# Expert stage of a hybrid layer step: one weight row per column group, partial sums added in a selecting matmul, and the gate copy ahead of the partial-sum copy

## The chip, the cores and the metric

The kernel runs on one core of one Trainium2 chip. The metric is the device time of the whole kernel in microseconds. Three runs of the kernel before are known, and one of them was profiled.

## The reference

One layer for 1024 prompt tokens and 8 sample tokens, width 1024, float32. First a mixer (a gated linear recurrence and a state-space part that share one input projection, then one output projection), then a mixture of experts, each followed by a residual and a layer norm. The change concerns the experts only:

```python
# 4 groups of 8 experts; a token takes the best group, then its 2 best experts
hb = jax.nn.silu(xb @ w_gate[e]) * (xb @ w_up[e])   # (1024 -> 512)
y  = hb @ w_down[e]                                 # (512 -> 1024)
# summed over a token's two experts with the gate weights
```

There are 32 experts; each has three weights of 2 MB (gate, up, down), 6.29 MB together. 1032 tokens times two experts make 2064 rows.

## The kernel before

**Stages.** Adaptive modulation and layer norm, the input projection, the convolutions and scans, the output projection with the router (up to about 910 us in the profile), a short stretch in which VectorE and TensorE work out which token goes to which expert, the expert stage (924 to 1570 us), and the final sum and layer norm.

**Units.** The rows of one expert are cut into units of 32 tokens (`CAP`), and units run in the order of the experts; here there are 82. A loop over pairs of units (`Fori(1, pairs)`) has the same body on each engine. The 32 tokens of a unit lie on the 128 partitions as four quarters of 256 features (`QW` is 4): partition 32*q + r holds quarter q of token r. An indirect DMA on POOL's queue gathers them (L1745), another one scatters the results (L1753).

**Weights.** The buffer `ring` has three parts of 12288 floats a partition (gate 4096, up 4096, down 4096): part 0 is `wcur`, from which TensorE reads, and two slots into which SP's queue loads the next experts (`load_gate_up` L1621, `load_down` L1627). The last DMA of an expert's three to land lets SP raise `we_here` (L1643). When a unit is the first of a new expert, ScalarE copies the gate weights from the slot to `wcur` in four chunks (`gate_copy`, L1908), VectorE the up weights in four chunks (`up_copy`, L2439) and the down weights in one (`down_copy`, L2449). Chunk q may be copied as soon as the last unit of the old expert has finished its quarter q. A slot's next load waits for these copies. Whether a unit is the first of an expert is read from the table `ctl` at run time, and the copies stand in an `If`.

**One unit on TensorE.** `x_turn` (L2078): two transposes of the gathered 128x256 tile, of its even and its odd columns. `gate_up` (L2090): for each quarter q and each half c, the 32-column input tile against 256 weight columns, four at a time, one per 32-column group of the array: groups 0 and 1 take the two halves of the gate output, 2 and 3 those of the up output. All eight steps add up in bank 3 of PSUM. ScalarE copies the bank to `hb` (`hb_out`, L1888). `h_turn` (L2099): two transposes of `hb` into bank 4, so that the hidden features lie on partitions. Then `half_tanh` on ScalarE (L1893) and two products on VectorE (`h_out`, L2410 and L2414) make silu(gate) * up as `hT`. `down` (L2108): four steps of four matmuls of 256 columns into bank 6, which ScalarE copies out (`y_out`, L1898).

**The order.** Each engine's order is written out by hand, with waits on semaphores. TensorE's body for unit u is h_turn(u), gate_up(u+1), x_turn(u+2), down(u). VectorE's is h_out(u), up_copy(u+2), x_out(u+2), the two index copies, down_copy(u+1). ScalarE's is

```python
half_tanh(j * 2 + b)
hb_out(j * 2 + (b + 1))
gate_copy(j * 2 + (b + 2), j * 2 + (b + 1))
y_out(j * 2 + b, j, b)
```

`hb_out(u)` waits until gate_up(u) is complete. `h_turn(u)` waits for `hb_out(u)`, and `gate_up(u)` for each chunk of the gate and the up copy. SP's order for expert x is: wait for the landing of x, raise `we_here`, wait for the down copy of x-1 and issue the down load of x+1, wait for the gate and up copies of x and issue the gate and up loads of x+2.

Of the kernel before, what the change touches and what calls it, by code (L numbers as in the profile page):

```python
# [23 lines left out]
I32 = mybir.dt.int32  # L24
U32 = mybir.dt.uint32
ALU = mybir.AluOpType
# [3 lines left out]
P = 128  # L30
# [13 lines left out]
NE = 32  # L44
NG = 4
EG = NE // NG
FF = 512
# [31 lines left out]
def build_step(nc, x_prompt, x_sample, c_prompt, c_sample, state_lru_conv, state_lru_h, state_ssd_conv,  # L79
# [7 lines left out]
    def sb(name, shape, dt=F32, scope=None):  # L87
        return (scope or ctx).enter_context(nc.sbuf_tensor(name, shape, dt))
# [4 lines left out]
    with ctx:  # L93
# [1299 lines left out]
        gsm = sb("gsm", [P, 12, NTT])  # L1393
        rowidx = sb("rowidx", [P, P])
        slot_step = sb("slot_step", [P, NE])
        lane = sb("lane", [P, 2])
# [52 lines left out]
        yo = [at3(R1 + 512 + DQ * b, DQ) for b in range(2)]  # L1449
        FH = FF // 2  # L1450
        hb, xT = at3(R1 + 1024, FH), at2(11264, 2, P)
        hT, hth, h1 = [at3(R1 + 1280 + 128 * i, 2, 2 * CAP) for i in range(3)]
        idxT, idxS = [at3(R1 + 1664 + NBLK * i, NBLK).bitcast(I32) for i in range(2)]
        ctl = at3(R1 + 1664 + 2 * NBLK, 3 * NBLK + 2 * NE + 1).bitcast(I32)

# [115 lines left out]
        with nc.Block() as block:  # L1571
            @block.sync
            def _(sp):
# [51 lines left out]
                def load_down(x):  # L1625
                    s = SLOTS - x % SLOTS if x else 0
                    sp.dma_start(ring[:, SLOT * s + 8192:SLOT * s + 12288].rearrange("p (c n) -> p c n", c=FF // P),  # L1627
                                 w_down[0, x].rearrange("(c p) n -> p c n", p=P)).then_inc(we_loaded[s], 16)

# [63 lines left out]
            def _(gp):  # L1693
# [7 lines left out]
                step(gp.memset(slot_step[:, :], float(SLOT)))  # L1701
                step(gp.memset(slot_step[:, 0::2], -float(SLOT)))
                gp.tensor_copy(lane[:, 0:1], lane_int[:, 0:1]).then_inc(gpsimd_once, 1)

# [67 lines left out]
            def _(act):  # L1772
# [109 lines left out]

                half = PS[:, 4, 0:2 * P].rearrange("p (c m r) -> p c m r", c=2, m=2)

                def hb_out(u):
                    act.wait_ge(gu_mm, u * QW + QW)
                    act.wait_ge(hT_mm, u)
                    act.activation(hb, PS[:, 3, 0:FH], ACT.Copy).then_inc(hb_ready, 1)  # L1888

# [25 lines left out]
                act.wait_ge(we_here, 1)  # L1915
                act.sem_inc(gate_copied, QW)
                hb_out(0)
                gate_copy(1, 0)
                for u in range(2):
                    half_tanh(u)  # L1920
                    hb_out(u + 1)
                    gate_copy(u + 2, u + 1)
                    y_out(u, 0, u)
                with act.Fori(1, pairs) as j:
                    for b in range(2):
                        half_tanh(j * 2 + b)
                        hb_out(j * 2 + (b + 1))
                        gate_copy(j * 2 + (b + 2), j * 2 + (b + 1))
                        y_out(j * 2 + b, j, b)
# [23 lines left out]
            def _(pe):  # L1953
# [127 lines left out]
                def gate_up(u):  # L2081
                    pe.wait_ge(xT_ready, u + 1)
                    pe.wait_ge(hb_ready, u)
                    for q in range(QW):
                        pe.wait_ge(gate_copied, u * QW + (q + 1))
                        pe.wait_ge(up_copied, u * QW + (q + 1))
                        for c in range(2):
                            for g in range(4):
                                w = 4096 * (g // 2) + 1024 * q + 512 * c + FH * (g % 2)
                                mm = pe.matmul(PS[32 * g:32 * g + 32, 3, 0:FH], xT[:, c, CAP * q:CAP * q + CAP],  # L2090
                                               wcur[:, w:w + FH], start=(q == 0 and c == 0),
                                               stop=(q == QW - 1 and c == 1))
                        mm.then_inc(gu_mm, 1)

                def h_turn(u):
                    pe.wait_ge(hb_ready, u + 1)
                    pe.wait_ge(hT_ready, u)
                    for c in range(2):
                        mm = pe.transpose(PS[:, 4, P * c:P * c + P], hb[:, P * c:P * c + P], ident[:, :])  # L2099
                    mm.then_inc(hT_mm, 1)  # L2100

                def down(u):
                    pe.wait_ge(hT_ready, u + 1)
                    pe.wait_ge(down_copied, u + 1)
                    pe.wait_ge(yo_ready, u)
                    for c in range(FF // P):
                        for g in range(4):
                            mm = pe.matmul(PS[32 * g:32 * g + 32, 6, 0:DQ], hT[:, c % 2, CAP * (c // 2):CAP * (c // 2) + CAP],  # L2108
                                           wcur[:, 8192 + 1024 * c + DQ * g:8192 + 1024 * c + DQ * g + DQ],
                                           start=(c == 0), stop=(c == FF // P - 1))  # L2110
                    mm.then_inc(down_mm, 1)
# [41 lines left out]
            def _(ve):  # L2153
# [246 lines left out]

                half = PS[:, 4, 0:2 * P].rearrange("p (c m r) -> p c m r", c=2, m=2)

# [158 lines left out]
```

## Time and profile before

| | us |
|---|---|
| median of three runs | 1647.62 |
| lowest and highest | 1646.49, 1650.44 |
| the profiled execution's own time | 1646.49 |
| its span in the profile | 1644.9 |
| PE, DVE, ACT, POOL busy | 1400.3, 956.0, 555.8, 298.0 |
| HBM read and written | 324.15 MB, 45.73 MB |

The span goes from the first to the last instruction that the profile holds; 1.6 us of the execution's time lie around it. PE is the matmul part of TensorE and PEld its weight loads, DVE is VectorE, ACT ScalarE, POOL GpSimd, SP the queue that issues most DMAs. Matmuls are pipelined, so PE busy does not mean PE at its peak. Where two records of a matmul stand for one matmul of the program, float32 is done in two passes.

### The profile page before, as it was taken

Reading aid. Unit: us, or ns where it says so; the run is one execution under the profiler, and the core shown is the slowest. Engines: PE = TensorE matmul, PEld = TensorE weight load, DVE = VectorE, ACT = ScalarE, POOL = GpSimd, SP = SyncE. Lnnn points to the kernel's source line nnn. Section 1 sums busy time; section 2 is a strip of 40 time slices with the busy share of each in tenths; the row PEclk is TensorE's granted clock in tenths of the full one; section 3 lists DMA queues with packets and bytes.
Section 4 is the critical chain, followed back from the end, with each engine's and each line's share of the span. In section 5 each row is a group of like instructions: output and inputs, shape, how many; then the busy total and the mean of one; then the engine's idle time right before and its main releaser. Section 6 shows DMA issues by size and latency. Waiting matters only on the chain.

```text
span 1644.9 us, 36956 instructions
## 1 busy us (share of the span) xinstructions
PE 1400.3 (85%) x13487; PEld 1033.7 (63%) x13487; DVE 956.0 (58%) x1693; ACT 555.8 (34%) x849; POOL 298.0 (18%) x315
## 2 busy tenths in 40 slices
PE   4799999979999995999993799899879898957672
PEld 4688989978888884885882555455435554524330
DVE  6755545668889996976776533424432424334349
ACT  3322224326665656422221133323422223233210
POOL 4000002110000001000000233334332433323300
PEclk8999999999999997999996899999989999977786
DMA  9666216443444328523328696929995949999852
GB/s 283 215 232 235 78 53 212 139 139 115 141 133 128 106 94 287 171 77 93 103 77 348 243 378 231 409 101 370 377 406 204 409 157 371 379 355 403 338 205 105
DMA packets 169600, 366.06 MB, mean 223 GB/s; under 512 B 16040, under 2 KB 94944, under 8 KB 166328
## 3 DMA queue, kind: packets, MB, share of 16 engines
q1 hardware_dynamic: 150472, 308.19, 51.2%
q0 software_dynamic: 18480, 54.80, 9.6%
q10 hardware_dynamic: 576, 2.10, 0.4%
q8 instruction: 46, 0.75, 0.2%
q14 instruction: 26, 0.21, 0.0%
HBM read 324.15 MB, written 45.73 MB: 225 GB/s over the span
## 4 chain that ended last, share of the span: by engine, by line
PE 35%; DMA 9%; DVE 7%; issue 4%; DVEq 2%; ACT 2%; SPq 2%; ACTq 1%; POOLq 0%
PE PS L2090 13%; PE PS L1965 9%; DMA ring<-in_w_down_dram 8%; PE PS L2108 5%; PE PS L2144 1%; DVE ring L2449 1%; ACT ring L1908 1%; PE PS L2078 1%; PE PS L2099 1%; PE PS L1996 1%; PE PS L2031 1%; SPq L1601 1%; PE PS L1988 1%; DVEq L2429 1%; DVEq L2425 0%
## 5 line engine op out<-in xcount | busy, mean ns | idle before, releaser
L886 PE MATMUL PS<-big 128*128 128x352 f32 x2592 | 433.7, 327 | 1.6 <-DVE big L1140 1.6
L886 PEld LDWEIGHTS PS<-big 128*128 128x128 f32 x2592 | 422.3, 190 | 10.4 <-issue 6.7
L2090 PE MATMUL PS<-ring,arena 128*32 128x256 f32 x5248 | 336.4, 407 | 92.0 <-ACT ring L1908 80.5
L2090 PEld LDWEIGHTS PS<-ring,arena 128*32 128x32 f32 x5248 | 182.5, 117 | 222.4 <-ACT ring L1908 105.6
L1745 POOL DMA_INDIRECT lower<-v_d,icur x84 | 105.2, 1253 | 356.3 <-DVE icur L2418 345.2
L2108 PE MATMUL PS<-ring,lower 128*32 128x256 f32 x2624 | 158.7, 382 | 1.0 <-DVE lower L2414 1.0
L1908 ACT ACTIVATE ring<-ring 128x1024 f32 x124 | 120.8, 1045 | 86.5 <-SPq L1643 47.5
L2439 DVE COPY ring<-ring 128x1024 f32 x124 | 77.5, 688 | 122.3 <-SPq L1643 78.5
L1888 ACT ACTIVATE lower<-PS 128x256 f32<-128x256 f32 x82 | 31.4, 383 | 285.3 <-PE PS L2090 285.3
L1753 POOL DMA_INDIRECT f_d<-lower,scur x82 | 112.6, 1374 | 80.5 <-ACT lower L1898 47.7
L2108 PEld LDWEIGHTS PS<-ring,lower 128*32 128x32 f32 x2624 | 77.7, 109 | 52.7 <-DVE lower L2414 1.2
L2449 DVE COPY ring<-ring 128x4096 f32 x31 | 71.2, 2297 | 50.7 <-issue 31.3
L2406 DVE COPY arena<-PS 128x256 f32<-128x256 f32 x82 | 34.6, 422 | 112.6 <-PE PS L2078 112.6
L1965 PE MATMUL PS<-low 128*128 128x512 f32 x256 | 82.3, 403 | 14.8 <-DVE big L2166 12.6
L2410 DVE SCALAR_TENSOR_TENSOR lower<-lower,PS 128x128 f32<-128x128 f32 x82 | 23.3, 285 | 122.3 <-ACT lower L1893 110.2
L1965 PE MATMUL PS<-big,low 128*128 128x512 f32 x256 | 80.1, 395 | 0.0
L1965 PE MATMUL PS<-low,big 128*128 128x512 f32 x256 | 79.8, 393 | 0.0
L1898 ACT ACTIVATE lower<-PS 128x256 f32<-128x256 f32 x82 | 30.8, 375 | 102.1 <-PE PS L2108 102.1
L1965 PEld LDWEIGHTS PS<-low 128*128 128x128 f32 x256 | 47.1, 191 | 24.8 <-issue 16.2
L1101 DVE TENSOR_TENSOR big<-arena,big 128x1024 fp32r<-128x1024 f32 x20 | 24.5, 1225 | 60.9 <-ACT big L671 60.8
L1965 PEld LDWEIGHTS PS<-low,big 128*128 128x128 f32 x256 | 48.6, 190 | 10.7
L1965 PEld LDWEIGHTS PS<-big,low 128*128 128x128 f32 x256 | 48.6, 190 | 10.7
(426 smaller groups left out, 1819.6 us busy)
## 6 DMA issues: line engine op xcount, KB each, us to landing
ring<-in_w_gate_dram SPq DMA_DIRECT2D x32, 2048.0 KB, 7.5
ring<-in_w_up_dram SPq DMA_DIRECT2D x32, 2048.0 KB, 12.7
ring<-in_w_down_dram SPq DMA_DIRECT2D x32, 2048.0 KB, 20.0
arena<-in_w_ada_dram SPq DMA_DIRECT2D x16, 1024.0 KB, 5.1
arena<-in_w_in_dram SPq DMA_DIRECT2D x20, 512.0 KB
upper<-in_w_ada_dram SPq DMA_DIRECT2D x8, 1024.0 KB, 11.7
upper<-in_w_in_dram SPq DMA_DIRECT2D x16, 512.0 KB
arena<-acs_d SPq DMA_DIRECT2D x8, 1024.0 KB, 4.8
```

Of the source, the lines that this page charges most:

```text
L886: mm = pe.matmul(PS[:, 3 * b + a, 0:CH], wss[b][:, i, k, :], us[:, j, k, a * CH:(a + 1) * CH], start=(k == 0 and (i, j) == PARTS[0]), stop ...
L1745: gp.indirect_dma_start(xg[b], None, v_q, bass.IndirectOffsetOnAxis(ap=icur[b][:, :], axis=0), bounds_check=QW * (SEQ + DEC) - 1, oob_is_e ...
L1753: gp.indirect_dma_start(f_q, bass.IndirectOffsetOnAxis(ap=scur[b][:, :], axis=0), yo[b], None, bounds_check=QW * 2 * (SEQ + DEC) - 1, oob_ ...
L1888: act.activation(hb, PS[:, 3, 0:FH], ACT.Copy).then_inc(hb_ready, 1)
L1898: act.activation(yo[b], PS[:, 6, 0:DQ], ACT.Copy).then_inc(yo_ready, 1)
L1908: act.activation(wcur[:, 1024 * q:1024 * q + 1024], ring[:, bass.ds(w + 1024 * q, 1024)], ACT.Copy).then_inc(gate_copied, 1)
L1965: mm = pe.matmul(PS[:, bank + n, :], (yh[h % 2], yl3[h % 3])[a][:, k, :], (WH, WL)[b][i][:, 512 * n:512 * n + 512], start=(k == 0 and (a, ...
L2090: mm = pe.matmul(PS[32 * g:32 * g + 32, 3, 0:FH], xT[:, c, CAP * q:CAP * q + CAP], wcur[:, w:w + FH], start=(q == 0 and c == 0), stop=(q = ...
L2108: mm = pe.matmul(PS[32 * g:32 * g + 32, 6, 0:DQ], hT[:, c % 2, CAP * (c // 2):CAP * (c // 2) + CAP], wcur[:, 8192 + 1024 * c + DQ * g:8192 ...
L2406: ve.tensor_copy(xT, PS[:, 0, 0:2 * P].rearrange("p (c t) -> p c t", c=2)).then_inc(xT_ready, 1)
L2439: ve.tensor_copy(wcur[:, 4096 + 1024 * q:5120 + 1024 * q], ring[:, bass.ds(w + (4096 + 1024 * q), 1024)]).then_inc(up_copied, 1)
L2449: ve.tensor_copy(wcur[:, 8192:12288], ring[:, bass.ds(w + 8192, 4096)]).then_inc(down_copied, 1)
```

## The change

- In `gate_up` each of the four column groups now takes a full weight row of 512 columns: groups 0 and 1 the gate weights of half c = 0 and c = 1, groups 2 and 3 the up weights of c = 0 and c = 1. The two halves of the contraction therefore stay in separate groups of partitions as partial sums. There are 16 matmuls of 512 columns a unit where there were 32 of 256.
- `hb` holds 128x512 partial sums where it held 128x256 sums, and `hb_out` copies the whole bank.
- `h_turn` now adds the two partial sums as it turns them: four matmuls with every fourth column of `hb` as the stationary operand and a new 128x64 matrix `pick` of ones and zeros as the moving one. `pick` is made once from the identity on POOL.
- The hidden features come out in another order (4*p + c in place of 128*c + p), and `load_down` loads the down weights in that order, so that a partition's four rows are one contiguous piece of 16 KB in place of four of 4 KB.
- On ScalarE `gate_copy` now stands ahead of `hb_out`.
- Buffers behind `hb` move by 256 floats.

```diff
+        pick = sb("pick", [P, 2, CAP])
...
-        FH = FF // 2
-        hb, xT = at3(R1 + 1024, FH), at2(11264, 2, P)
-        hT, hth, h1 = [at3(R1 + 1280 + 128 * i, 2, 2 * CAP) for i in range(3)]
+        hb, xT = at3(R1 + 1024, FF), at2(11264, 2, P)
+        hT, hth, h1 = [at3(R1 + 1536 + 128 * i, FF // P, CAP) for i in range(3)]
...
                 def load_down(x):
                     s = SLOTS - x % SLOTS if x else 0
-                    sp.dma_start(ring[:, SLOT * s + 8192:SLOT * s + 12288].rearrange("p (c n) -> p c n", c=FF // P),
-                                 w_down[0, x].rearrange("(c p) n -> p c n", p=P)).then_inc(we_loaded[s], 16)
+                    sp.dma_start(ring[:, SLOT * s + 8192:SLOT * s + 12288],
+                                 w_down[0, x].rearrange("(p c) n -> p (c n)", p=P)).then_inc(we_loaded[s], 16)
...
+                four = ident[:, :].rearrange("p (m j r) -> p m j r", m=2, j=2)
+                step(gp.tensor_tensor(pick[:, :, :], four[:, :, 0, :], four[:, :, 1, :], ALU.add))
...
-                half = PS[:, 4, 0:2 * P].rearrange("p (c m r) -> p c m r", c=2, m=2)
+                half = PS[:, 4, 0:2 * CAP * (FF // P)].rearrange("p (c m r) -> p c m r", m=2, r=CAP)
...
-                    act.activation(hb, PS[:, 3, 0:FH], ACT.Copy).then_inc(hb_ready, 1)
+                    act.activation(hb, PS[:, 3, :], ACT.Copy).then_inc(hb_ready, 1)
...
                 with act.Fori(1, pairs) as j:
                     for b in range(2):
                         half_tanh(j * 2 + b)
+                        gate_copy(j * 2 + (b + 2), j * 2 + (b + 1))
                         hb_out(j * 2 + (b + 1))
-                        gate_copy(j * 2 + (b + 2), j * 2 + (b + 1))
                         y_out(j * 2 + b, j, b)
...
-                        for c in range(2):
-                            for g in range(4):
-                                w = 4096 * (g // 2) + 1024 * q + 512 * c + FH * (g % 2)
-                                mm = pe.matmul(PS[32 * g:32 * g + 32, 3, 0:FH], xT[:, c, CAP * q:CAP * q + CAP],
-                                               wcur[:, w:w + FH], start=(q == 0 and c == 0),
-                                               stop=(q == QW - 1 and c == 1))
+                        for g in range(4):
+                            part, c = g // 2, g % 2
+                            mm = pe.matmul(PS[32 * g:32 * g + 32, 3, :], xT[:, c, CAP * q:CAP * q + CAP],
+                                           wcur[:, 4096 * part + 1024 * q + 512 * c:4096 * part + 1024 * q + 512 * c + FF],
+                                           start=(q == 0), stop=(q == QW - 1))
...
-                    for c in range(2):
-                        mm = pe.transpose(PS[:, 4, P * c:P * c + P], hb[:, P * c:P * c + P], ident[:, :])
+                    for c in range(FF // P):
+                        mm = pe.matmul(PS[:, 4, 2 * CAP * c:2 * CAP * c + 2 * CAP], hb[:, c::FF // P],
+                                       pick[:, :, :].rearrange("p m r -> p (m r)"), start=True, stop=True)
...
-                            mm = pe.matmul(PS[32 * g:32 * g + 32, 6, 0:DQ], hT[:, c % 2, CAP * (c // 2):CAP * (c // 2) + CAP],
+                            mm = pe.matmul(PS[32 * g:32 * g + 32, 6, 0:DQ], hT[:, c, :],
```

## Rows read from the trace of the kernel before

**Rows 1.** The page: the span in 40 slices, and the chain by line.
```profile
PE   4799999979999995999993799899879898957672
...
DMA  9666216443444328523328696929995949999852
...
PE PS L2090 13%; PE PS L1965 9%; DMA ring<-in_w_down_dram 8%; PE PS L2108 5%; PE PS L2144 1%; DVE ring L2449 1%; ACT ring L1908 1%; PE PS L2078 1%; PE PS L2099 1%; PE PS L1996 1%; PE PS L2031 1%; SPq L1601 1%; PE PS L1988 1%; DVEq L2429 1%; DVEq L2425 0%
```
**Rows 2.** Five stretches, L2090 alone: length, PE and PEld busy (records), clock, DMA share, GB/s.
```profile
924.00:1105.50 181.50, 101.70 (x1664) 54.77 (x1664) 0.98 0.71 276
1105.50:1266.50 161.00, 86.37 (x1344) 46.49 (x1344) 0.94 0.86 339
1266.50:1440.00 173.50, 94.76 (x1536) 52.66 (x1536) 0.97 0.82 319
1440.00:1545.50 105.50, 41.01 (x512) 21.62 (x512) 0.77 0.98 388
1545.50:1570.00 24.50, 12.61 (x192) 6.97 (x192) 0.94 0.44 169
```
**Rows 3.** Timeline of a quiet unit: start us, us, engine, line, operation, count.
```profile
1073.80 3.66 PE L2090 MATMUL PS<-ring,arena 128*32 128x256 f32 x64
...
1077.39 0.51 PE L2078 MATMUL PS<-ident,lower 128*128 128x128 f32 x2
...
1077.83 1.93 PE L2108 MATMUL PS<-ring,lower 128*32 128x256 f32 x32
...
1079.70 0.44 PE L2099 MATMUL PS<-ident,lower 128*128 128x128 f32 x2
...
1080.07 3.66 PE L2090 MATMUL PS<-ring,arena 128*32 128x256 f32 x64
```
**Rows 4.** Timeline of a change of expert whose weights are there.
```profile
1098.84 3.66 PE L2090 MATMUL PS<-ring,arena 128*32 128x256 f32 x64
...
1099.19 0.28 ACT L1893 ACTIVATE lower<-PS 128x128 f32<-128x128 f32 x1
...
1104.65 2.95 ACT L1908 ACTIVATE ring<-ring 128x1024 f32 x3 [1.70 <-issue]
...
1105.76 1.59 PE L2090 MATMUL PS<-ring,arena 128*32 128x256 f32 x24 [0.58 <-ACT ring L1908]
```
**Rows 5.** Waits of 924 to 1570; the down copies of all, the up copies from 1440.
```profile
PE PS L2090 <- ACT ring L1908: 80.5, 26, 8.8
...
L2449 DVE COPY ring<-ring x31: 2293/2294/2350, 938.4 to 1554.0; 128x4096 f32 x31
...
L2439 DVE COPY ring<-ring x28: 684/686/695, 1446.3 to 1544.5; 128x1024 f32 x28
```
**Rows 6.** Weight loads and matmuls by line: min/median/max ns, first and last start.
```profile
L2090 PE MATMUL PS<-ring,arena x5248: 376/379/637, 924.8 to 1563.2; 128*32 128x256 f32 x195
...
L824 PE MATMUL PS<-arena,upper x128: 592/592/617, 72.2 to 169.4; 128*32 128x512 f32 x128
...
L2099 PEld LDWEIGHTS PS<-ident,lower x164: 137/139/143, 928.9 to 1565.3; 128*128 128x128 f32 x164
...
L2078 PEld LDWEIGHTS PS<-ident,lower x164: 194/203/223, 923.7 to 1556.9; 128*128 128x128 f32 x164
...
L2070 PEld LDWEIGHTS PS<-arena x36: 186/192/192, 919.7 to 923.6; 128*128 128x128 f32 x36
```
**Rows 7.** ScalarE's copies out of PSUM in two sizes.
```profile
L1888 ACT ACTIVATE lower<-PS x82: 383/383/385, 928.5 to 1563.6; 128x256 f32<-128x256 f32 x82
...
L1803 ACT ACTIVATE big_end<-PS,rs x1: 687/687/687, 761.7 to 761.7; 128x512 f32<-128x512 f32 x1
```
**Rows 8.** The chain in order of time: start us, us, engine and line, count.
```profile
919.80 4.20 PE PS L2070 x36
```
**Rows 9.** Timeline of SP and of ACT: a gate load's issue, the copies of it.
```profile
1443.04 0.37 SPq L1621 DMA_DIRECT2D ring<-in_w_gate_dram  x1
...
1463.11 3.90 ACT L1908 ACTIVATE ring<-ring 128x1024 f32 x4 [7.99 <-SPq L1643]
```

More of the change, by code:

```diff
@@ L1449, in build_step @@
         yo = [at3(R1 + 512 + DQ * b, DQ) for b in range(2)]
-        FH = FF // 2
-        hb, xT = at3(R1 + 1024, FH), at2(11264, 2, P)
-        hT, hth, h1 = [at3(R1 + 1280 + 128 * i, 2, 2 * CAP) for i in range(3)]
-        idxT, idxS = [at3(R1 + 1664 + NBLK * i, NBLK).bitcast(I32) for i in range(2)]
-        ctl = at3(R1 + 1664 + 2 * NBLK, 3 * NBLK + 2 * NE + 1).bitcast(I32)
+        hb, xT = at3(R1 + 1024, FF), at2(11264, 2, P)
+        hT, hth, h1 = [at3(R1 + 1536 + 128 * i, FF // P, CAP) for i in range(3)]
+        idxT, idxS = [at3(R1 + 1920 + NBLK * i, NBLK).bitcast(I32) for i in range(2)]
+        ctl = at3(R1 + 1920 + 2 * NBLK, 3 * NBLK + 2 * NE + 1).bitcast(I32)
         gate2, ln2g, ln2b = [at2(7168 + D * i, D) for i in range(3)]
@@ L1916, in _ @@
                 act.sem_inc(gate_copied, QW)
+                gate_copy(1, 0)
                 hb_out(0)
-                gate_copy(1, 0)
                 for u in range(2):
                     half_tanh(u)
+                    gate_copy(u + 2, u + 1)
                     hb_out(u + 1)
-                    gate_copy(u + 2, u + 1)
                     y_out(u, 0, u)
@@ L2399, in _ @@
                 ve.tensor_scalar(ctl[0:1, 2 * NBLK:3 * NBLK], PS[0:1, 5, 2 * P:2 * P + NBLK], float(2 * SLOT), None, ALU.add)                    .then_inc(vector_once, 1)
-                half = PS[:, 4, 0:2 * P].rearrange("p (c m r) -> p c m r", c=2, m=2)
+                half = PS[:, 4, 0:2 * CAP * (FF // P)].rearrange("p (c m r) -> p c m r", m=2, r=CAP)
                 def x_out(u):
```

## The prediction

> **What bounds the kernel now.** I read the page first: its 40 slices and its chain by line [rows 1]. The change touches only the expert stage, the slices from the 23rd on. There two limits take turns: slices with the DMA engines at 9 tenths, and slices with PE at 9. The chain's largest entries after it are the gate/up matmuls (L2090, 13%), the landing of a down weight (8%) and the down matmuls (L2108, 5%). To see where each limit rules I cut the stage at four expert changes and counted gate/up records [rows 2]; a unit has 64 of them. Units in the five stretches: 26, 21, 24, 8 and 3. The first three (71 units) take from the first record at 924.8 [rows 6] to 1440, some 515.5 us, with DMA at 0.71 to 0.86. The fourth takes 105.5 us for 8 units, DMA 0.98: there the weights set the pace.
>
> A quiet unit comes from the timeline [rows 3]: gate/up starts at 1073.80 and 1080.07, so a period is 6.27 us: gate/up and its step 3.6, x_turn 0.44 (1077.39 to 1077.83), down 1.87, h_turn 0.37 (1079.70 to 1080.07). ACT's copy of the sums (L1888, 0.38 us [rows 7]) has the 2.3 us of x_turn and down to hide in. 71 periods would be 445 us, so the first three stretches hold 70 us of waits. The expert change shows one of them [rows 4]: ACT copies the gate weights only behind L1888 and 1.70 us of its own issue, so gate/up starts 6.92 after the last one, 0.65 late. The other, larger kind is a weight that has not landed. The list of waits gives PE 80.5 us behind ACT's gate copy [rows 5], and that copy itself can stand 7.99 us waiting for the arrival notice, L1643 [rows 9].
>
> **The change part by part.**
> *Gate/up.* 16 matmuls of 512 columns in place of 32 of 256. Four column groups of the array run together: the 64 records make 16 groups, and with the last record's 0.38 taken off, (3.66 - 0.38)/15 = 0.22 us from group to group [rows 3, 6]. Matmuls of the new shape stand in an earlier stage (L824, 32 wide, 512 columns): 592 ns against 379, 213 more for 256 more columns. So 8 groups, 0.43 apart: 7 x 0.43 + 0.59 = 3.6 again. Saving 0 (bounds -0.05 to +0.1 a unit). Half the instructions, the same columns.
>
> *Copy of the partial sums.* 128x512 instead of 128x256. 128x256 takes 383 ns, a scaled 128x512 687 [rows 7]. I take 0.63, near the latter, which also scales by a column. In a quiet unit it is hidden by x_turn and down, 2.3 us.
>
> *h_turn.* This is the cost. Out go two PE transposes, which the profile lists as one record each (164 records for 82 units, L2099). In come four ordinary float32 matmuls, two records each (L2070 has 36 records for 18 matmuls): 8 weight loads of 128 columns, each with 64 moving columns. Eighteen such matmuls in a row, with 104 moving columns, take 4.20 us [rows 8], 0.117 a record with the tail, 0.112 without. As the load is the larger part there, I take it that the load sets this pace; it lasts 192 ns [rows 6], so 80 ns of a load overlap the next. A transpose's load is cheaper: 139 - 80 = 59 ns. The new loads also read every fourth float of hb. The trace has stride two only: x_turn reads every second float, and its load takes 203 ns against h_turn's 139, so 123 against 59, twice the dense one, though the whole step is only 0.07 longer (0.44 against 0.37) for two loads, which makes it 0.09 each. Low bound for a load at stride four: 0.112, the dense pace, if the plain mode is slow enough to swallow the stride. High bound: twice stride two's 0.12, 0.24. Between them I take 0.20, near twice the 0.09 to 0.12 of stride two: from dense to stride two the time grows with the stretch of memory that a load walks through, and stride four doubles that once more. h_turn becomes 0.37 - 2 x 0.059 + 8 x 0.20 = 1.85, so +1.5 us a unit, period 7.76 (low +0.79, high +1.81).
>
> The Trainium skill speaks of just this: SBUF — State Buffer, Specifications (TRN2), gives 16-byte lines, with full bandwidth only from two hits a line on, each cross to a new line paying; the rows agree that stride matters, but they show a loss at two hits a line already. The same page (Door 1: The DMA port swizzle) says float32 may step by 4 for free; by that the pass stays at 0.112, which is the first rival below. x_turn's row speaks against it.
>
> *Order on ACT.* The gate copy goes ahead of the partial-sum copy. At a change of expert with the weights there: tanh ends 0.63 after gate/up starts (L1893), issue 1.70 [rows 4], four copies 3.90 [rows 9], then the sum copy 0.63: 6.9 after gate/up started. PE wants it at 5.9 (1079.70 - 1073.80 [rows 3]). So 1.0 us of wait for each of 24 changes (31 in all by L2449's copies, 7 of them in the fourth stretch by L2439's 28 in fours [rows 5]), in place of the 70 us. Behind the waiting ACT stand the sum copy and y_out; h_turn, and with it the next gate/up, wait for them. With weights that come late the copies no longer overlap gate/up: arrival, 3.90, 0.63, h_turn 1.85, then gate/up, against arrival plus one chunk now.
>
> *Do weights still come late?* A slot is freed when a gate copy ends; the next weights for it are copied at the earliest 20.1 us later (issue 1443.04, copies 1463.11) [rows 9]; in steady flow an expert's 6.29 MB at 388 GB/s is 16.2 us. The trace counts the units between copies; most neighbours have four or more together. Where two have three, ACT is ready for the third expert's weights 0.63 + 1.85 + 2 x 7.76 + 2.33 = 20.3 after that freeing: just in time. So in the first three stretches almost no wait for DMA is left (2 us allowed, for a run of three short experts in the second stretch, the one with the highest DMA share of the three [rows 2]). In the fourth, seven experts for 8 units, DMA still rules and hides the added PE work.
>
> *The down load.* One 16 KB piece per partition instead of four of 4 KB. Same bytes; the stage already moves 388 GB/s. I take 0, bounds -2 us and, if long pieces went slower, the last rival. `pick`, one POOL operation before the stage, is hidden by the output projection, some 0.5 us were it not. The moved buffers cost nothing.
>
> **The sum.** First three stretches: 71 x 7.76 = 551, plus 24, plus 2 = 577, against 515.5: +61.5. Fourth: its first weights are asked for 5 us earlier relative to gate/up (copies before h_turn), its end comes 4 us later after the last arrival: -1. Fifth: three units at +1.5, less a gate/up no longer paced by copies (-1.6): +3. Together +63.5 on the profiled execution's 1646.5, hence 1710; the median is 1.1 higher, hence 1711.
>
> **Rivals.**
> 1. *Stride costs nothing in the plain mode*: +0.79 a unit. 71 x 7.06 = 501, plus 24, plus 14 (weights at three-unit pairs come 2 us late four times, and 6 us at the three short experts) = 539: +23.5. With -1 and +1: 1671. For it: the plain load is slow anyway, 0.112 against 0.059 dense. Against: x_turn.
> 2. *Faster.* ACT's early copies return more than h_turn costs. Place: PE's wait at the expert change. If the eight loads ran at the dense transposing pace (0.059), +0.35 a unit, and ACT were ready in time (no 1.0): 71 x 6.62 = 470, plus 22 of late weights: 492, so -24: 1623. With the 1.0 it is level, about 1646. It decides at some 0.4 us added per unit with the 1.0, 0.7 without. Against: 36 records at 0.112 dense.
> 3. *The 16 KB pieces are slower.* If a down load took twice its 5.4 us, 29 experts need 157 us more, of which the DMA's present idle share (0.14 to 0.29 of 515 us) covers some 100: with h_turn's part hidden less, about 1750. Nothing in the rows speaks for it.
> 4. *The change does not do what it says* in the gate/up part (no time from fewer matmuls): that is part of my forecast.
>
> **How the numbers follow.** Forecast 0.58 (its own range 1690 to 1738, loads of 0.17 to 0.24); rival 1 0.26 (1655 to 1690); rival 2 0.08 faster and 0.03 level; rival 3 0.05. The range 1655 to 1738 holds the first two, bar their edges. Within 0.3% is about what this kernel's measurement cannot tell from no change. Faster 0.08, same 0.03, slower 0.89.
>
> **What would show it.** L2090: 2624 records of 128x512, a gate/up still 3.6 us. h_turn's line: 656 records, its span 1.9 us a unit (1.15 for rival 1), its load near 280 ns (80 + 200; 192 for rival 1). The quiet period 7.8. PE waits for ACT's sum copy about 1 us at most changes; waits on L1643 small outside the last seven experts. Wrong if the load at stride four is dense or far above 0.24, if ACT's copies start later than tanh plus 1.7, or if the down load takes longer to land.

## The result and the profile after

| | before | after |
|---|---|---|
| median, us | 1649.03 | 1732.49 |
| lowest and highest, four runs | 1646.49, 1651.24 | 1729.73, 1734.10 |
| span of the profiled execution, us | 1644.9 | 1734.5 |
| ratio, 95% interval | | 1.0505 [1.0482, 1.0529] |

The change makes the kernel 5.05% slower. Line numbers of the changed kernel: gate/up L2091, h_turn L2100, x_turn L2080, down L2110, the gate copy L1910, the partial-sum copy L1890, half_tanh L1895, the up copy L2441, the arrival notice still L1643.

The page of the changed kernel first, the lines that answer to [rows 1]. The slices at 9 of DMA have thinned out, and h_turn (L2100) stands in the chain with 9%, where it had 1%.

```profile
PE   4899999889999959999928999999989999977772
...
DMA  9666136443334356223296849358984838789742
...
PE PS L2091 15%; PE PS L1967 9%; PE PS L2100 9%; PE PS L2110 6%; DMA ring<-in_w_down_dram 4%; ACT ring L1910 3%; PE PS L2146 1%; PE PS L2080 1%; DVE ring L2451 1%; PE PS L1998 1%; PE PS L2033 1%; ACT lower L1890 1%; SPq L1601 1%; PE PS L1990 1%; DVE st L2505 0%
```

The same five stretches as in [rows 2], cut at the same units (32 records of gate/up a unit now), same columns.

```profile
927.40:1144.00 216.60, 101.13 (x832) 25.64 (x832) 0.97 0.60 232
1144.00:1327.00 183.00, 82.67 (x672) 20.68 (x672) 0.95 0.76 298
1327.00:1525.30 198.30, 90.76 (x768) 23.20 (x768) 0.98 0.71 279
1525.30:1630.00 104.70, 38.57 (x256) 8.96 (x256) 0.79 1.00 403
1630.00:1652.00 22.00, 13.04 (x96) 3.14 (x96) 0.90 0.32 121
```

The first three stretches take 597.9 us from the first gate/up at 927.5, against some 515.5: +82.4. The fourth takes 104.7 against 105.5. The spans of the two profiled executions lie 89.6 us apart, the medians 83.5. The rest of the 89.6 us is small: the stage starts 2.7 later (927.5 against 924.8, ahead of any of the changed work), the three last units take 21.7 us from 1630.0 to the end of the last gate/up (1651.1 + 0.6) against 18.1 (1545.5 to 1563.6), and what follows takes 1.5 more, one h_turn. The loss lies where the DMA engines have room (0.60 to 0.76), none of it where they are full.

TensorE's timeline, the changed kernel: a quiet unit from 1053.17 on, ahead of it a unit in a disturbed stretch, behind it a change of expert whose weights were there (it answers to [rows 3, 4]). The number in brackets at the end of a line is the time that the engine stood idle before it, and what ended that.

```profile
1041.59 2.08 PE L2100 MATMUL PS<-pick,lower 128*128 128x64 f32 x8 [0.78 <-ACT lower L1890]
...
1043.60 5.34 PE L2091 MATMUL PS<-ring,arena 128*32 128x512 f32 x32
...
1051.16 2.08 PE L2100 MATMUL PS<-pick,lower 128*128 128x64 f32 x8
1053.17 3.64 PE L2091 MATMUL PS<-ring,arena 128*32 128x512 f32 x32
1056.74 0.51 PE L2080 MATMUL PS<-ident,lower 128*128 128x128 f32 x2
1057.18 1.93 PE L2110 MATMUL PS<-ring,lower 128*32 128x256 f32 x32
1059.82 2.08 PE L2100 MATMUL PS<-pick,lower 128*128 128x64 f32 x8 [0.70 <-ACT lower L1890]
1061.83 3.64 PE L2091 MATMUL PS<-ring,arena 128*32 128x512 f32 x32
```

Gate/up takes 3.64 us, as before. h_turn, from its start to that of the next gate/up, takes 2.01 (1051.16 to 1053.17) where it took 0.37. With the 3.57 to x_turn, 0.44 and 1.87 the quiet period is 7.89. At the change it waits 0.70 for the partial-sum copy. The unit at 1043.60 shows something that the forecast did not have: the same 32 matmuls in 5.34 us.

ScalarE in the same change: the gate copy ends at 1059.28, and only then come the partial sums.

```profile
1053.28 0.28 ACT L1895 ACTIVATE lower<-PS 128x128 f32<-128x128 f32 x1 [1.59 <-PE PS L2100]
1055.38 3.90 ACT L1910 ACTIVATE ring<-ring 128x1024 f32 x4 [1.83 <-PE PS L2091]
1059.19 0.57 ACT L1890 ACTIVATE lower<-PS 128x512 f32<-128x512 f32 x1
```

Durations by line, which answer to [rows 6, 7] (min/median/max ns). h_turn's load takes 329 ns where the dense one of L2070 took 192.

```profile
L2091 PE MATMUL PS<-ring,arena x2624: 592/592/1062, 927.5 to 1651.1; 128*32 128x512 f32 x188
...
L2100 PEld LDWEIGHTS PS<-pick,lower x656: 307/329/332, 933.2 to 1654.9; 128*128 128x128 f32 x164
L2100 PE MATMUL PS<-pick,lower x656: 397/397/497, 933.2 to 1655.0; 128*128 128x64 f32 x164
...
L1890 ACT ACTIVATE lower<-PS x82: 571/597/598, 932.6 to 1651.7; 128x512 f32<-128x512 f32 x82
```

And the waits of the stage, which answer to [rows 5]: PE's 80.5 us for the gate copy are gone, 53.6 for the partial sums have come.

```profile
PE PS L2100 <- ACT lower L1890: 53.6, 28, 7.8
...
ACT ring L1910 <- SPq L1643: 49.2, 6, 8.9
```

The 597.9 us come apart in TensorE's timeline, unit by unit. 71 quiet periods of 7.887 (the median of the units without an expert change) make 560.0. Of the 24 changes, 20 are longer by 0.75 to 1.05 us because the sum copy is late, 16.6 in all; one, at 1267.6, by 5.4, for weights that came late; three are not longer. Ten gate/ups take 5.0 to 5.3 us instead of 3.64: 16.1 in all. 560.0 + 16.6 + 5.4 + 16.1 = 598.1.

### The profile page after: what moved, and what is told of

Its sections match the earlier page's. It is cut to its first block, busy times and chain, and to the rows that moved or that the text cites. A ratio compares the mean times of both kernels' runs of the same rounds, so it can differ in the third digit from the quotient of the medians.

```text
span 1734.5 us, 32723 instructions
## 1 busy us (share of the span) xinstructions
PE 1528.4 (88%) x11355; PEld 1078.1 (62%) x11355; DVE 957.2 (55%) x1693; ACT 577.0 (33%) x849; POOL 303.0 (17%) x316
## 4 chain that ended last, share of the span: by engine, by line
PE 44%; DVE 5%; DMA 5%; ACT 4%; issue 2%; SPq 2%; DVEq 1%; ACTq 0%; POOLq 0%
PE PS L2091 15%; PE PS L1967 9%; PE PS L2100 9%; PE PS L2110 6%; DMA ring<-in_w_down_dram 4%; ACT ring L1910 3%; PE PS L2146 1%; PE PS L2080 1%; DVE ring L2451 1%; PE PS L1998 1%; PE PS L2033 1%; ACT lower L1890 1%; SPq L1601 1%; PE PS L1990 1%; DVE st L2505 0%
## 5 line engine op out<-in xcount | busy, mean ns | idle before, releaser
L2091 PE MATMUL PS<-ring,arena 128*32 128x512 f32 x2624 | 326.2, 642 | 0.5 <-DVE arena L2408 0.5
L2100 PE MATMUL PS<-pick,lower 128*128 128x64 f32 x656 | 171.1, 407 | 53.6 <-ACT lower L1890 53.6
L2100 PEld LDWEIGHTS PS<-pick,lower 128*128 128x128 f32 x656 | 159.3, 327 | 89.0 <-ACT lower L1890 68.0
L2091 PEld LDWEIGHTS PS<-ring,arena 128*32 128x32 f32 x2624 | 81.6, 117 | 176.8 <-issue 157.8
L1747 POOL DMA_INDIRECT lower<-v_d,icur x84 | 100.3, 1194 | 459.9 <-DVE icur L2420 319.1
L1910 ACT ACTIVATE ring<-ring 128x1024 f32 x124 | 121.2, 1046 | 129.0 <-PE PS L2091 79.7
L2110 PE MATMUL PS<-ring,lower 128*32 128x256 f32 x2624 | 158.6, 382 | 1.0 <-DVE lower L2416 1.0
L2441 DVE COPY ring<-ring 128x1024 f32 x124 | 78.0, 689 | 101.3 <-PE PS L2091 52.0
L1755 POOL DMA_INDIRECT f_d<-lower,scur x82 | 121.7, 1484 | 61.0 <-issue 50.0
L2110 PEld LDWEIGHTS PS<-ring,lower 128*32 128x32 f32 x2624 | 77.0, 109 | 53.7 <-DVE lower L2416 1.1
L1890 ACT ACTIVATE lower<-PS 128x512 f32<-128x512 f32 x82 | 48.3, 589 | 185.9 <-PE PS L2091 185.9
L1895 ACT ACTIVATE lower<-PS 128x128 f32<-128x128 f32 x82 | 22.8, 278 | 138.0 <-PE PS L2100 138.0
L2080 PEld LDWEIGHTS PS<-ident,lower 128*128 128x128 f32 x164 | 26.1, 208 | 67.9 <-issue 67.9
## 6 DMA issues: line engine op xcount, KB each, us to landing
ring<-in_w_down_dram SPq DMA_DIRECT2D x32, 2048.0 KB, 18.2
```

Of the source, the lines that this page charges most:

```text
L1747: gp.indirect_dma_start(xg[b], None, v_q, bass.IndirectOffsetOnAxis(ap=icur[b][:, :], axis=0), bounds_check=QW * (SEQ + DEC) - 1, oob_is_e ...
L1755: gp.indirect_dma_start(f_q, bass.IndirectOffsetOnAxis(ap=scur[b][:, :], axis=0), yo[b], None, bounds_check=QW * 2 * (SEQ + DEC) - 1, oob_ ...
L1890: act.activation(hb, PS[:, 3, :], ACT.Copy).then_inc(hb_ready, 1)
L1910: act.activation(wcur[:, 1024 * q:1024 * q + 1024], ring[:, bass.ds(w + 1024 * q, 1024)], ACT.Copy).then_inc(gate_copied, 1)
L2080: mm = pe.transpose(PS[:, 0, P * c:P * c + P], xg[b][:, c::2], ident[:, :])
L2091: mm = pe.matmul(PS[32 * g:32 * g + 32, 3, :], xT[:, c, CAP * q:CAP * q + CAP], wcur[:, 4096 * part + 1024 * q + 512 * c:4096 * part + 102 ...
```

## The experiments

Each was timed in turns with the kernel before, v1_split in 5 rounds and the others in 3. The kernel before had a median of 1650.49 beside e1, e3, e4 and e5, and of 1650.66 beside e2, e6, e7 and v1; the last row is from the result above.

| kernel | h_turn, us | ACT's order | median, us | ratio, 95% interval |
|---|---|---|---|---|
| before | 0.37 | sums, four chunks | 1650.5 | |
| e3_order_alone | 0.37 | four chunks, sums | 1629.93 | 0.9877 [0.9848, 0.9906] |
| v1_split | 0.37 | one chunk, sums, three | 1631.16 | 0.9877 [0.9853, 0.9901] |
| e7_dense_oldorder | 1.03 | sums, four chunks | 1673.72 | 1.0133 [1.0101, 1.0166] |
| e1_dense_turn | 1.03 | four chunks, sums | 1664.69 | 1.0076 [1.0048, 1.0104] |
| e5_stride_two | 1.08 | four chunks, sums | 1663.63 | 1.0077 [1.0047, 1.0108] |
| e2_dense_16k | 1.03 | four chunks, sums | 1667.83 | 1.0094 [1.0066, 1.0122] |
| e4_old_order | 2.01 | sums, four chunks | 1708.73 | 1.0360 [1.0328, 1.0392] |
| e6_after_split | 2.01 | one chunk, sums, three | 1701.45 | 1.0306 [1.0277, 1.0336] |
| after | 2.01 | four chunks, sums | 1732.49 | 1.0505 [1.0482, 1.0529] |

**What the stride costs.** Theory: h_turn is slow because its loads read every fourth float. Rival: four float32 matmuls are slow however they read.

```diff
 # e1_dense_turn: the changed kernel; the down weights are loaded as before
-                        mm = pe.matmul(PS[:, 4, 2 * CAP * c:2 * CAP * c + 2 * CAP], hb[:, c::FF // P],
+                        mm = pe.matmul(PS[:, 4, 2 * CAP * c:2 * CAP * c + 2 * CAP], hb[:, P * c:P * c + P],
```

> The changed kernel, but h_turn reads hb in four dense blocks of 128 columns in place of every fourth column, and the down weights are loaded in the old order, so in 4 KB pieces. Theory (the strided weight loads are the cost): a load falls from 329 to about 192 ns and comes every 0.112 us, h_turn from 2.01 to about 1.15 us, the quiet period from 7.88 to 7.03; 71 units give back 61 us, late weights take some 14 of it, so about 1685 us, ratio to the kernel before 1.02. Rival (eight loads and matmuls cost the same however they read, or the cost lies in gate/up or in the order on ACT): h_turn stays near 2.0 and the time above 1720.

```diff
 # e5_stride_two: the changed kernel; the down weights are loaded in two pieces of 8 KB a partition
-                                       hb[:, c::FF // P],
+                                       hb[:, 2 * P * (c // 2) + c % 2:2 * P * (c // 2) + 2 * P:2],
```

> The changed kernel, but h_turn's stationary operand is every second column of a half of hb, not every fourth; the down weights come in 8 KB pieces. If a load costs by the 16-byte stretches it touches (128 at stride four, 0.23 us a load), 64 stretches give 0.115, hidden in the plain load's own 0.112: h_turn 1.15 to 1.2, the time as with dense blocks, about 1685. If any stride halves the plain pace, a load takes 0.22 at stride two as well: h_turn 2.0, about 1730. If the time grows with the step in between: 0.17, h_turn 1.6, about 1707.

Dense: 1664.69 us, 67.8 less than the changed kernel. Stride two: 1663.63, no different from dense. Both are some 20 us below the 1685 expected. The turn takes 1.03 where 1.15 was expected, so 71 periods give back 70 us and not 61; and of the 14 us that late weights were to take again, only 3 went, to waits of all kinds (the first three stretches are 67.0 us shorter). The theory holds, with sizes that were off. h_turn's line in the dense kernel and then in the one with stride two:

```profile
L2100 PEld LDWEIGHTS PS<-pick,lower x656: 186/192/338, 932.1 to 1584.6; 128*128 128x128 f32 x164
L2100 PE MATMUL PS<-pick,lower x656: 275/275/477, 932.1 to 1584.6; 128*128 128x64 f32 x164
```

```profile
L2100 PEld LDWEIGHTS PS<-pick,lower x656: 192/196/336, 933.0 to 1586.1; 128*128 128x128 f32 x164
L2100 PE MATMUL PS<-pick,lower x656: 281/281/476, 933.0 to 1586.2; 128*128 128x64 f32 x164
```

The load takes 192, 196 and 329 ns at stride one, two and four. It does not grow with the stretch walked through: stride two doubles that and costs 4 ns. The step lies between two floats of each 16 bytes and one. The timelines of quiet units say the same, first the dense kernel, then stride two: the eight passes take 1.03, 1.08 and, in the changed kernel, 2.01 us.

```profile
1012.07 1.10 PE L2100 MATMUL PS<-pick,lower 128*128 128x64 f32 x8
1013.10 3.64 PE L2091 MATMUL PS<-ring,arena 128*32 128x512 f32 x32
```

```profile
1018.76 1.16 PE L2100 MATMUL PS<-pick,lower 128*128 128x64 f32 x8
1019.84 3.64 PE L2091 MATMUL PS<-ring,arena 128*32 128x512 f32 x32
```

The Trainium skill has both readings on one page, SBUF — State Buffer. By Specifications (TRN2), a 16-byte line gives full bandwidth from two hits on: these three durations agree. By Door 1: The DMA port swizzle, float32 may step by 4 for free: the 329 ns against 192 speak against it, and the measurement decides. All three are plain loads. For the loads of a transpose, stride two is not free: x_turn's takes 203 ns where h_turn's dense one took 139 [rows 6]. So the price of the turn falls into two parts: 1.03 - 0.37 = 0.66 us a unit for four float32 matmuls in place of two transposes, and 0.98 for the stride.

**The size of the pieces.** The two kernels above also load the down weights in smaller pieces. This one keeps the 16 KB pieces and makes the loads dense by letting ACT write `hb` in another order.

```diff
 # e2_dense_16k: the changed kernel, h_turn as in e1_dense_turn
-                    act.activation(hb, PS[:, 3, :], ACT.Copy).then_inc(hb_ready, 1)
+                    act.activation(hb.rearrange("p (c r) -> p r c", c=FF // P),
+                                   PS[:, 3, :].rearrange("p (r c) -> p r c", c=FF // P), ACT.Copy).then_inc(hb_ready, 1)
```

> The changed kernel, with ACT writing the partial sums to hb in such an order that the four weight loads of h_turn read adjacent floats; the down weights still come in 16 KB pieces. It differs from the dense kernel with 4 KB pieces (1664.7 us) in the size of the pieces and in ACT's strided pass. Theory (the stride is the whole of the load's price and the pieces cost nothing): h_turn's load 190 ns, quiet period 6.9, time 1664, within 5. Rival (long pieces cost time under load): 1675 or more, with the down load longer from issue to landing than with 4 KB pieces. A third outcome: the strided ACT pass is slower than 0.63 us; hidden in a quiet unit up to 2.3 us, but it would add its excess at each of 31 changes of expert.

1667.83 us, 3.1 above the dense kernel, and the interval of the one reaches over the other's. h_turn's load is again 192 ns at the median. What differs is ACT's copy:

```profile
L1890 ACT ACTIVATE lower<-PS x82: 1009/1104/1120, 934.4 to 1589.7; 128x512 f32<-128x512 f32 x82
```

That is 0.5 us more than the 597 ns of the straight copy, and the wait at a change grows from 0.69 to 1.13. That is the third outcome, and it shows in the waits but hardly in the time: the 3.1 us are within the noise. The theory holds: with the 16 KB pieces kept, the dense loads give back 64.7 us of the 67.8, slower ACT pass included. The landings say the same of the pieces. From a down load's issue to its landing the median is 20.0 and 20.1 us with 4 KB pieces (before, dense), 19.3 with 8 KB, and 18.3 and 18.2 with 16 KB (this kernel, the changed one): the long pieces are not slower.

**The order on ACT, by itself and undone.**

```diff
 # e3_order_alone: the kernel before, with this alone (and so in the first units, ahead of the loop)
 # e4_old_order: the changed kernel with this undone
                         half_tanh(j * 2 + b)
-                        hb_out(j * 2 + (b + 1))
                         gate_copy(j * 2 + (b + 2), j * 2 + (b + 1))
+                        hb_out(j * 2 + (b + 1))
```

> The kernel before with only ACT's order changed: the gate copy ahead of the copy of the sums. Theory: of the 70 us of waits in the first three stretches, changes of expert keep some 0.7 us each (24 of them, 17 us) and late weights some 30, so 20 us faster than before, about 1628, ratio 0.987. Rival (the order costs time: with late weights four copies, the sum copy and h_turn now follow each other, 4 us each time, and there are about 20 late arrivals): level or up to 20 us slower, 1650 to 1670.

> The changed kernel with ACT's old order, the copy of the sums ahead of the gate copy. Theory: with h_turn at 2.0 us the old order hides the first gate chunk (it is copied 7.0 us after gate/up began, the next gate/up wants it at 7.9), so the 0.77 us at each change goes and nothing takes its place: quiet changes 7.9 instead of 8.65 us, 10 to 18 us faster than the changed kernel, 1715 to 1722. Rival (the new order is what saves time at the changes): the changes get longer than 8.65 and the whole slower than 1732, by up to 50 us.

The same edit gains 20.6 us on the kernel before (1629.93, near the 1628 of its theory) and costs 23.8 on the changed one (1708.73 without it, 6 us below the bracket of its theory). The profiled executions of the kernel before and of the order alone have spans 14.8 us apart, and the stretches tell where most of that lies: 173.7, 157.9 and 171.1 us for the first three, 502.7 together from 923.7 on, against 515.5.

```profile
923.60:1097.30 173.70, 100.19 (x1664) 56.92 (x1664) 0.99 0.74 288
1097.30:1255.20 157.90, 83.63 (x1344) 46.22 (x1344) 0.95 0.88 346
1255.20:1426.30 171.10, 96.09 (x1536) 54.07 (x1536) 0.96 0.83 324
```

A change of expert whose weights were there, in the timeline of the order alone:

```profile
1090.36 3.66 PE L2090 MATMUL PS<-ring,arena 128*32 128x256 f32 x64
```

```profile
1092.80 3.90 ACT L1908 ACTIVATE ring<-ring 128x1024 f32 x4 [1.82 <-issue]
```

The gate copy starts 2.4 us after gate/up, where it started 5.8 after it [rows 4]. It is tempting to say that the slot then comes free earlier, and the next weights with it. Compared unit by unit, the two traces do not show that. A change of expert that stands alone gains nothing: the three units from 1098.84 on take 20.0 us, and the same three in the order alone 20.1. The gain lies where one unit's change of expert is followed by another at the next unit. There are seven such places in the first three stretches; five of them hold 14.1 us of gain and the other two 0.2. The first two units of the stage gain 1.3, and all the rest gives back 2.8. The first of the five places, the kernel before and then the order alone:

```profile
957.85 3.90 ACT L1908 ACTIVATE ring<-ring 128x1024 f32 x4 [2.02 <-issue]
960.57 5.35 PE L2090 MATMUL PS<-ring,arena 128*32 128x256 f32 x64 [2.52 <-DVE arena L2406]
```

```profile
951.34 3.90 ACT L1908 ACTIVATE ring<-ring 128x1024 f32 x4 [1.95 <-PE PS L2090]
955.97 3.66 PE L2090 MATMUL PS<-ring,arena 128*32 128x256 f32 x64
```

In the old order the gate copy of the first change ends at 954.26, and only then comes half_tanh (954.42, against 949.12 in the new order). VectorE's up copy for the second change follows that (957.49 against 952.20), as does ACT's own second gate copy. That copy waits for no weights here, only for its place in the order. Gate/up then starts 2.5 us late, and it takes 5.35 us instead of 3.66. ACT's waits for the arrival notice (L1643) in the first three stretches are even longer in the new order: 30.4 us against 13.5. So the gain is that of two neighbouring changes that no longer hold each other up.

At a period of 7.88 us the old order has room for both copies: in e4_old_order the second of two neighbouring changes keeps gate/up waiting for 0.64 us at most (but for the one place where weights come late). There the new order brings little more than its own wait. To see how the two balance, the same comparison at h_turn 1.03:

```diff
 # e7_dense_oldorder: e1_dense_turn with ACT's order as before
                         half_tanh(j * 2 + b)
+                        hb_out(j * 2 + (b + 1))
                         gate_copy(j * 2 + (b + 2), j * 2 + (b + 1))
-                        hb_out(j * 2 + (b + 1))
```

> The changed kernel with dense weight loads in h_turn (1664.7 us with the new order) and ACT's old order. The order alone gains 20 us on the kernel before (h_turn 0.37) and costs 24 us on the changed one (h_turn 2.0). Theory A (its gain is in weights that come late and shrinks as the period grows; its cost, the wait at each change, stays): at h_turn 1.04 it lies between, 1655 to 1672. Rival B (its cost comes with the turn by matmuls, whatever the stride): 1640 to 1648, the new order costing 20 or more here too.

1673.72: the new order gains 9.0 us here (the two intervals, [1.0101, 1.0166] and [1.0048, 1.0104], just overlap; the runs do not, 1669.63 to 1677.16 against 1659.36 to 1666.26). That is between the gain of 20.6 and the loss of 23.8, as theory A had it, though the time is 2 us outside its bracket; B falls. The reason that theory A gives, late weights, is at most part of it. In the old order the second of two neighbouring changes keeps gate/up waiting for 1.9 to 2.9 us here; in the new one h_turn waits 0.7 to 1.8 us there (but for the one place where weights come late in both). The new order is worth less as the turn gets longer.

**Where the 23.8 us come from.** Twenty changes longer by 0.83 make 16.6, not 23.8. In the changed kernel gate/ups of 5.3 us could be the rest. If they come from the waits, an order without the waits must be free of them.

```diff
 # e6_after_split: the changed kernel (where hb_out stood behind gate_copy); v1_split: the kernel before, with this edit
                         for q in range(QW):
+                            if q == 1:
+                                hb_out(before)
                             act.wait_ge(gu_mm, before * QW + (q + 1))
...
                     with act.If(new < 1):
+                        hb_out(before)
                         act.sem_inc(gate_copied, QW)
...
                         half_tanh(j * 2 + b)
-                        hb_out(j * 2 + (b + 1))
```

> The changed kernel with the split order on ACT: first gate chunk, sum copy, other three chunks. Theory A (of the 24 us between the changed kernel, 1732.5, and the one with the old order, 1708.7, part is the 0.77 us of wait at each change and part the clock that falls after it): both go, and late weights are rare too, period 7.88 at changes as well: first three stretches 71 x 7.88 + 5 to 10, time 1695 to 1702. Rival B (the clock falls because of the slow weight loads in h_turn, whatever ACT does): 24 x 0.77 = 18 us come back and the clock stays as it was, 1712 to 1716.

1701.45 us, 31.0 below the changed kernel: theory A, and B falls. TensorE's timeline of one of the same changes (the one that waited 0.78 at 1041.59 above is now the unit at 1031.79; 1039.68 and 1047.57 are the next two):

```profile
1031.79 2.08 PE L2100 MATMUL PS<-pick,lower 128*128 128x64 f32 x8
1033.80 3.64 PE L2091 MATMUL PS<-ring,arena 128*32 128x512 f32 x32
...
1039.68 2.08 PE L2100 MATMUL PS<-pick,lower 128*128 128x64 f32 x8
1041.69 3.64 PE L2091 MATMUL PS<-ring,arena 128*32 128x512 f32 x32
...
1047.57 2.08 PE L2100 MATMUL PS<-pick,lower 128*128 128x64 f32 x8
```

Both changes in it run at the quiet period of 7.89. The granted clock says what the 5.34 us were. Gate/up alone, the changed kernel in the first 3.7 us of its long unit, then the split kernel in a unit of the same part of the stage (columns as in [rows 2]):

```profile
1043.60:1047.30 3.70, 3.70 (x20) 1.02 (x24) 0.55 1.01 404
```

```profile
1041.70:1045.30 3.60, 3.60 (x32) 0.93 (x32) 1.00 1.03 411
```

The DMA share is the same, so it is not that. The clock in the long one is 0.55, most of the time the lower of the two levels, 1.2 GHz: 20 matmuls in 3.7 us where the other has 32 in 3.6. Ahead of the fall TensorE had waited 0.78 us and then gone through eight slow loads. Over the whole stage of the changed kernel (ten of them in the first three stretches), each of the 16 gate/ups over 3.7 us stands right behind an h_turn that had waited, and none behind one that had not. In the split kernel six are left, each behind a wait of 5 to 8 us for late weights. In the dense kernel, among the first 24 changes, 17 waits of about 0.7 us and three of 1.2 to 1.65 are followed by no such gate/up; three, of 1.8, 3.2 and 6.1 us, are. The shortest wait that is followed by one where the loads are not at stride four is 1.36 us, in the dense kernel with 16 KB pieces. So in these traces the fall comes after idle time, and where slow loads follow it 0.7 us can do. Why it follows 9 of the 20 short waits and not the other 11 is open.

The kernel before has such gate/ups as well. Nine in its first three stretches take 5.15 to 6.51 us instead of 3.66, each behind a wait of over 2.3 us, and the granted clock in the first 3.7 us of each is 0.50 to 0.67. The one shown above, at 960.57 (columns as in [rows 2]):

```profile
960.60:964.30 3.70, 3.70 (x44) 2.44 (x48) 0.59 1.02 413
```

The first three stretches of the split kernel show the sum: 203.5, 175.1 and 189.3, that is 567.9: 560.0 for 71 periods, 8.1 for one late weight and 1.2 for the gate/up behind it, less 1.5 in a shorter first period.

```profile
924.80:1128.30 203.50, 94.65 (x832) 24.37 (x832) 1.00 0.63 246
1128.30:1303.40 175.10, 77.69 (x672) 19.82 (x672) 0.97 0.78 312
1303.40:1492.70 189.30, 87.37 (x768) 22.50 (x768) 1.00 0.74 293
```

**A version that beats both.** The same split on the kernel before:

> The kernel before, with its own gate/up and h_turn, and ACT's order split: the first of the four gate chunks, then the copy of the sums, then the other three chunks. The sums are copied 4.0 us after gate/up starts (h_turn wants them at 5.5), and the chunks end at about 5.0, 6.0 and 7.0, ahead of the quarters that read them (6.8, 7.7, 8.6). Theory A (the gain of the gate copy ahead of the sum copy, 1629.9 us, came from slots freed earlier and is lessened by 1 us of wait at each change): the waits at the changes go, 1610 to 1622. Rival B (from there the DMA sets the pace and the freed time turns into later waits for the arrival notice): 1626 to 1632, the wait on L1643 grown by what the changes lose.

1631.16 us, not different from the order alone (1629.93): the time is rival B's. Both are 1.2% faster than the kernel before. The waits of TensorE and ACT in the stage, first the order alone, then the split:

```profile
ACT ring L1908 <- SPq L1643: 88.3, 11, 11.7
...
PE PS L2099 <- ACT lower L1888: 69.8, 28, 9.5
```

```profile
ACT ring L1910 <- SPq L1643: 108.8, 13, 12.1
...
PE PS L2099 <- ACT lower L1888: 47.4, 9, 8.6
```

The split takes 22.4 us of waiting for the sum copy away, and ACT waits 20.5 us more for weights, as rival B has it. There is more to it: gate/up's waits for VectorE's copy of the turned input (L2406), which stands behind the up copy, grow from 7.6 to 23.0 us. At a period of 6.27 much of the time won at a change is spent on the next wait, for an arrival or for VectorE; how much on each these runs do not separate.

## Why the prediction was right, and where its terms were off

Forecast 1711 (1655 to 1738), slower with 0.89; measured 1732.49, +83.5 where +63.5 was forecast. By steps:

- *Gate/up saves nothing.* Right: 3.64 us, 2624 records of 592 ns. Half the instructions bought no time.
- *h_turn 1.85 us.* It is 2.01, the load's pace 0.24 to 0.25 instead of 0.20, at the edge of the high bound (0.24). The term was mis-sized by 0.13 us a unit: 560.0 against 551, 9.0 us. Its reasoning was wrong in kind: it took the time to grow with the stretch walked through, from dense to stride two to stride four. Stride two costs 0.05 us in eight loads of this mode, stride four 0.98. The row it leaned on, x_turn's 203 ns against 139 [rows 6], is of transposes, and does not carry over to plain loads.
- *Rival 1, the stride free.* Tried as the dense kernel: its quiet period is 6.9 where the rival had 7.06, its time 1664.7 where it had 1671. What it says of the stride is true of stride two, which costs next to nothing.
- *Order on ACT, 1.0 us at each of 24 changes.* The mechanism is right (PE waits for the partial sums), the size too large: 20 changes longer by 0.83, 16.6 against 24, since three changes had no wait, and ScalarE starts the copy of the sums 6.0 us after gate/up (1059.19 against 1053.17), not 6.2.
- *Late weights, 2 us.* 5.4, in one place of the second stretch.
- *The step that was missing: TensorE's clock after the waits.* 16.1 us, the largest part of the error. The forecast let the added wait cost itself and nothing more. The trace of the kernel before could have told it: of the 70 us that the prediction calls waits, 15.9 are what the nine gate/ups named above take beyond 3.66, waits inside them included. That the time stayed inside the range, 5.5 us below its upper edge, is luck in this respect, for that edge was set for slower loads and not for the clock. The split order takes nearly all of both away: 16.6 for the waits and 14.9 for the gate/ups (16.1 - 1.2) by the timelines, against 31.0 by the medians.
- *Fourth stretch -1.* -0.8. *Fifth and end +3.* +3.6 and +1.5. The stage's start, 2.7 us later, is owed to nothing in the change that a run here shows: over the ten kernels the first gate/up starts anywhere from 923.7 to 929.3, in no order that follows the edits.
- *Down load in 16 KB pieces: 0.* Right; rival 3 falls. A down load lands after 18.2 us at the median where it took 20.0 before.
- *Rival 2, faster, "at some 0.4 us added per unit".* The order alone gains 20.6 at nothing added, and the dense kernel, 0.64 longer a unit (6.91 against 6.27), loses 14.2: a straight line between them crosses zero at 0.38. Only two points carry that line, so the agreement is worth little. The gain comes from neighbouring changes, and the wait of 1.0 at each change that the rival counts with is 0.2 to 0.7 at a change that stands alone.

The sum for the first three stretches: 577 + 9.0 - 7.4 + 3.4 + 16.1 = 598.1, against 597.9.

## What to carry to other kernels

Ask of every strided weight load how many floats of each 16 bytes it uses; for the plain loads here two were as good as four, and with one the load took 1.7 times as long. A transpose's load lost time at two already. An edit to the order of copies has no value of its own: the same two lines gained 20.6 us, gained 9.0 and cost 23.8 as the work between them grew, so it must be priced in the kernel that it ends up in. And a short wait on TensorE can cost double, through the clock of the matmuls behind it: in the changed kernel 16.6 us of waits at the changes came with 16.1 us of slower gate/ups.

## What the runs showed of the hardware

- A plain float32 load of 128 columns: 192, 196 and 329 ns at stride one, two and four; eight of them with 64-column matmuls pass in 1.03, 1.08 and 2.01 us.
- ScalarE's copy of 128x512 out of PSUM takes 597 ns straight and 1104 ns when it writes `hb` in scattered single floats.
- The granted clock fell to its lower level after 9 of 20 waits of 0.7 to 1.0 us where loads at stride four followed the wait. In the three kernels where they were dense or at stride two and the order was new, none of the waits of up to 1.3 us was followed by such a fall; the shortest that was took 1.36 us. A gate/up behind a short wait then took up to 5.34 us for 3.64.
- The median time from issue to landing of a 2 MB down load was 20.0 to 20.1 us in pieces of 4 KB a partition, 19.3 in pieces of 8 KB, and 18.2 to 18.3 in pieces of 16 KB.
